# Two evacuation banks instead of three, and the residual put into PSUM ahead of the last products of each norm

**Profile.** How to read it: one execution, slowest core, us unless ns; L and a number is a source line. 1 busy time by engine, 2 the same in 40 slices (tenths; PEclk the granted TensorE clock), 3 DMA queues, 4 the chain that set the end, 5 groups by cost and what they waited for, 6 DMA issues and landing times.

```text
span 315.9 us, 5162 instructions; the slowest of 8 cores (314.7 to 315.9 us)
## 1 busy us (share of the span) xinstructions
PE 305.8 (97%) x1890; PEld 267.9 (85%) x1890; DVE 195.7 (62%) x298; ACT 189.0 (60%) x282; POOL 128.7 (41%) x88
## 2 busy tenths in 40 slices
PE   6999999999999999999999999999999999999991
PEld 6778999998899999889889999888888888888881
DVE  2583556443656453225556337576999988888775
ACT  4564866545636823547455647636987777877630
POOL 4866822638567578663603996940000000000000
PEclk9999999999999999999999999999999999999998
DMA  7998850041873651944234698999999999999401
GB/s 170 314 337 263 250 136 3 1 133 35 193 187 115 127 80 35 240 161 138 99 95 169 172 285 251 305 300 325 313 320 324 342 337 352 297 315 350 146 1 66
DMA packets 18770, 63.85 MB, mean 202 GB/s; under 512 B 2480, under 2 KB 2480, under 8 KB 18744
## 3 DMA queue, kind: packets, MB, share of 16 engines
q1 hardware_dynamic: 18744, 63.51, 66.4%
HBM read 62.94 MB, written 0.56 MB: 201 GB/s over the span
## 4 chain that ended last, share of the span: by engine, by line
PE 94%; DMA 3%; DVE 2%; SPq 1%; issue 0%; ACT 0%; DVEq 0%
PE ps L1182 26%; PE ps L1184 25%; PE ps L1183 25%; PE ps L1369 4%; PE ps L1352 3%; DMA x_raw<-xt 3%; PE ps L1204 3%; PE ps L1320 2%; PE ps L1321 2%; PE ps L1226 1%; PE ps L1203 1%; SPq L642 1%; PE ps L1439 1%; DVE y L972 0%; DVE y L966 0%; PE ps L1404 0%
## 5 line engine op out<-in xcount | busy, mean ns | idle before, releaser
L744 POOL TENSOR_TENSOR w_lo<-raw,w_hi 128x1024 fp32r<-128x1024 f32 (+1 forms) x23 | 55.1, 2410 | 29.1 <-ACT w_hi L790 29.1
L1182 PE MATMUL ps<-w_hi,x_t 128*128 128x256 f32 (+1 forms) x216 | 61.3, 284 | 0.0
L1184 PE MATMUL ps<-w_hi,x_t 128*128 128x256 f32 (+1 forms) x216 | 60.7, 281 | 0.0
L1183 PE MATMUL ps<-w_lo,x_t 128*128 128x256 f32 (+1 forms) x216 | 60.5, 280 | 0.0
L1182 PEld LDWEIGHTS ps<-w_hi,x_t 128*128 128x128 f32 x216 | 40.8, 189 | 0.2
L1183 PEld LDWEIGHTS ps<-w_lo,x_t 128*128 128x128 f32 x216 | 40.8, 189 | 0.2
L1184 PEld LDWEIGHTS ps<-w_hi,x_t 128*128 128x128 f32 x216 | 40.7, 188 | 0.0
L1182 PE MATMUL ps<-x_t,w_hi 128*128 128x512 f32 x96 | 39.4, 411 | 0.7 <-DVE x_t L982 0.7
L1184 PE MATMUL ps<-x_t,w_lo 128*128 128x512 f32 x96 | 37.8, 394 | 0.0
L1183 PE MATMUL ps<-x_t,w_hi 128*128 128x512 f32 x96 | 37.7, 393 | 0.0
L790 ACT ACTIVATE w_hi<-raw 128x1024 fp32r<-128x1024 f32 (+1 forms) x30 | 31.1, 1054 | 10.2 <-PE ps L1184 5.7
(11 more groups left out here) (157 smaller groups left out, 713.9 us busy)
## 6 DMA issues: line engine op xcount, KB each, us to landing
raw<-w_gu SPq DMA_DIRECT2D x15, 512.0 KB, 10.7
raw_late<-w_gu SPq DMA_DIRECT2D x11, 512.0 KB, 7.4
raw<-w_feat SPq DMA_DIRECT2D x10, 512.0 KB, 5.3
raw_last<-w_gu SPq DMA_DIRECT2D x9, 512.0 KB, 9.3
raw_more<-w_gu SPq DMA_DIRECT2D x9, 512.0 KB, 13.2
raw<-w_out SPq DMA_DIRECT2D x8, 512.0 KB, 4.0
raw_late<-w_down SPq DMA_DIRECT2D x8, 512.0 KB, 11.4
raw<-w_q SPq DMA_DIRECT2D x6, 512.0 KB, 6.6
```

The source lines that it names most:

```text
L744: pool.tensor_tensor(lo, raw, hi.bitcast(F32), ALU.subtract).then_inc(lo_pool, 1)
L1182: pe.matmul(dst, w[0], v[0], start=first, stop=False)
L1183: pe.matmul(dst, w[0], v[1], start=False, stop=False)
L1184: return pe.matmul(dst, w[1], v[0], start=False, stop=last)
```

**Old kernel.**

- three runs, us: 336.86 (median), 336.94, 317.71
- the profiled execution's own time, us: 317.72
- its span, slowest core, us: 315.9 (cores 314.7 to 315.9)
- granted TensorE clock, by core: 0.993 to 0.998
- TensorE busy (matmul): 305.8 us, 97%
- VectorE, ScalarE, GpSimd busy: 195.7 us (62%), 189.0 us (60%), 128.7 us (41%)
- the chain that ended last: PE 94%, DMA 3%, DVE 2%, SPq 1%
- 209.7 to 215.6 us (first norm): DVE busy 5.62 of 5.90 us, PE busy with what keeps it warm

**Computes.**

```python
def hybrid_mixer(x, w_in, f_bias, conv_w, w_out, rel_bias):
    proj = x @ w_in
    ...
    out_a = stick_breaking_attention(...)   # 4 heads x 64
    out_b = dilated_window_attention(...)   # 4 heads x 64
    out_c = forgetting_attention(...)       # 4 heads x 64
    out_d = short_gated_conv(cv_b, cv_c, cv_h, conv_w)   # 256 channels
    mixed = jnp.concatenate([...], axis=-1)
    return mixed @ w_out

def swiglu_ffn(x, w_gate, w_up, w_down):
    return (jax.nn.silu(x @ w_gate) * (x @ w_up)) @ w_down

x = layer_norm(DN_ALPHA * x + hybrid_mixer(x, ...), ln1_g, ln1_b)
x = layer_norm(DN_ALPHA * x + swiglu_ffn(x, ...), ln2_g, ln2_b)
```

**Modification.** One of the three banks given out in turn (bank 2) is kept for the second half of the output projection: a product of identities opens it at the start, VectorE puts alpha times the residual into it during the third kind's values (`own`), and the output products are added to it there. The evacuation tasks share banks 0 and 1. The norms' sums stay in PSUM instead of in `y`. The second norm's last two quarters likewise get the residual and the sums so far ahead of the last products. The first norm goes in pieces of 128, 128, 256, 256 and 256 columns, and the turns of the second and third lie inside the first gate products. The table load for Silu goes from behind the third piece's copy to behind the first norm's square root. The gate and up sums of a group alternate between two banks.

```diff
-WARM_START, WARM_LN, WARM_TURNS = 44, 56, (10, 0, 0, 0)
+WARM_START, WARM_LN, WARM_TURN = 40, 38, 6
...
+            if kind == 2 and t == 5:
+                s.append(("own",))
...
-    s += [("o", 6), ("o", 7), ("ln1",), ("x1", 0), ("x1", 1), ("x1lo", 0)]
+    s += [("o", 6), ("o", 7), ("ln1",), ("x1", 0), ("x1", 1), ("x1lo", 0), ("x1", 2), ("x1lo", 1)]
...
-            s += [("gu", 0, 0), ("x1", 2), ("x1lo", 1), ("gu", 0, 1), ("x1", 3), ("x1lo", 2), ("gu", 0, 2),
-                  ("x1lo", 3), ("gu", 0, 3)]
+            s += [("gu", 0, 0), ("x1", 3), ("x1lo", 2), ("gu", 0, 1), ("x1", 4), ("x1lo", 3), ("gu", 0, 2),
+                  ("x1lo", 4), ("gu", 0, 3)]
...
-BANK.update({t: (n + 1) % 3 for n, t in enumerate(t for t in TASKS if t not in BANK)})
-
-O_BANKS = [b for b in range(3) if b != BANK["v", 2, ST - 1]]
+BANK.update({t: (n + 1) % 2 for n, t in enumerate(t for t in TASKS if t not in BANK)})
+
+SUM_BANK = 2
+LAST_V_BANK = BANK["v", 2, ST - 1]
+X1_CHUNKS = [(0, 1), (1, 2), (2, 4), (4, 6), (6, 8)]
+X1_BANKS = [4, 3, 5, 6, 7]
+O_BANKS = [1 - LAST_V_BANK, SUM_BANK]
...
+                    if n == 0:
+
+                        act.activation(table_t[:, :], eps_t[:, :], ACT.Silu)
...
+                elif what == "own":
+
+                    dve.wait_ge(own_loaded, 16)
+                    dve.wait_ge(sum_opened, 1)
+                    dve.tensor_scalar(ps[:, SUM_BANK, :], y[:, HALF:D], ALPHA, None, ALU.mult).then_inc(own_put, 1)
+
                 elif what == "ln1":
-                    sums(O_BANKS, [DONE["o", KC - 2], DONE["o", KC - 1]])
+                    dve.wait_ge(rows_loaded[0], 32)
+                    dve.wait_ge(done, DONE["o", KC - 2])
+                    added(slice(0, HALF), ps[:, O_BANKS[0], :], ps[:, O_BANKS[0], :])
+                    dve.wait_ge(y_added, 1)
+                    dve.bn_stats(stats[:, 0, :], ps[:, O_BANKS[0], :])
+                    dve.wait_ge(done, DONE["o", KC - 1])
+                    chain(dve.bn_stats(stats[:, 1, :], ps[:, SUM_BANK, :]))
+                    dve.bn_aggr(mv[:, :], stats[:, 0:2, :]).then_inc(ln_stats, 1)
...
                     for quarter in range(2):
-                        cols = slice(HALF + quarter * GW, HALF + (quarter + 1) * GW)
                         dve.wait_ge(done, DONE["end", 1 + quarter])
-                        dve.tensor_tensor(y[:, cols], y[:, cols], ps[:, 2 * quarter, 0:GW], ALU.add)\
-                           .then_inc(y_added, 1)
-                        dve.wait_ge(y_added, 5 + quarter)
-                        op = dve.bn_stats(stats[:, 1 + quarter, :], y[:, cols])
+                        op = dve.bn_stats(stats[:, 1 + quarter, :], ps[:, O_BANKS[quarter], 0:GW])
...
+            def opened(sums):
+
+                n = sums.shape[-1] // P
+                pe.matmul(sums, ident_bf[:, :], ident_bf[:, :].unsqueeze(1).broadcast_to([P, n, P]), start=True,
+                          stop=False).then_inc(sum_opened, 1)
...
-                        pe.wait_ge(x1_hi, 1)
-                        pe.matmul(ps[:, 0, :], x[0], w[0], start=True, stop=False)
-                        pe.matmul(ps[:, 0, :], x[0], w[1], start=False, stop=False)
-                        pe.wait_ge(x1_lo, 1)
-                        pe.matmul(ps[:, 0, :], x[1], w[0], start=False, stop=False)
+                        pe.wait_ge(x1_hi, k + 1)
+                        pe.matmul(ps[:, gu_bank(0), :], x[0], w[0], start=k == 0, stop=False)
+                        pe.matmul(ps[:, gu_bank(0), :], x[0], w[1], start=False, stop=False)
+                        x1_turned_piece(k + 1)
+                        pe.wait_ge(x1_lo, k + 1)
+                        op = pe.matmul(ps[:, gu_bank(0), :], x[1], w[0], start=False, stop=False)
```

More of the change, by code:

```diff
@@ L264, in not_before @@
         if u[0] in ("gu", "wd"):
-            return max(steps.index(("x1lo", 3)), min(uses[n]) - 9)
+            return max(steps.index(("x1lo", 4)), min(uses[n]) - 9)
         return -1
@@ L281, in plan @@
         if at >= 0 and u[:2] != ("wv", 0):
-            while steps[min(at + 1, len(steps) - 1)][0] in ("evac", "qrow", "silu", "mix", "mixsplit", "scan", "convsplit", "cum", "norm"):
+            while steps[min(at + 1, len(steps) - 1)][0] in ("evac", "qrow", "silu", "mix", "mixsplit", "scan", "convsplit", "cum", "norm", "own"):
                 at += 1
@@ L472, in pt_bank, with gu_bank, x1_turn @@
             return ps[:, PT_BANK + at if at < 2 else Z_BANK + at - 2, :]
+        def gu_bank(g):
+            return PV_BANK if g % 2 else LAST_V_BANK
+        def x1_turn(part):
+            first, end = X1_CHUNKS[part]
+            return ps[:, X1_BANKS[part], 0:(end - first) * P].rearrange("p (k n) -> p k n", n=P)
         def pt_before(n):
@@ L478, in layer @@
         ps = persistent.enter_context(nc.psum_tensor("ps", [P, 8, HALF], F32))
-        Z_BANK, PT_BANK, PV_BANK, Y_BANK, X1_BANK = 3, 5, 7, 3, 4
+        Z_BANK, PT_BANK, PV_BANK, Y_BANK = 3, 5, 7, 3
         taps = ps[:, Z_BANK, 0:P]
@@ L507, in layer @@
         ht_turned, ht_hi_done, ht_lo_done = sem("ht_turned"), sem("ht_hi_done"), sem("ht_lo_done")
+        sum_opened, own_put = sem("sum_opened"), sem("own_put")
         stored, dve_step = sem("stored"), sem("dve_step")
@@ L688, in _ @@
                         cols = slice(half * HALF, (half + 1) * HALF)
-                        sp.wait_ge(ln_done, 4 + half + 1)
+                        sp.wait_ge(ln_done, len(X1_CHUNKS) + half + 1)
                         sp.dma_start(out[:, cols], y[:, cols]).then_inc(stored, 16)
@@ L902, in _ @@
                     act.wait_ge(x1_turned, part + 1)
[L903 to L908, removed]
+                    act.activation(act_hi[:, slice(*X1_CHUNKS[part]), :], x1_turn(part), ACT.Copy).then_inc(x1_hi, 1)
                 elif what == "silu":
@@ L914, in _ @@
                         act.wait_ge(h_done, g - 1)
-                    act.activation(silu_t[:, g % 2, :], ps[:, g % 3, 0:GW], ACT.Silu).then_inc(silu_done, 1)
+                    act.activation(silu_t[:, g % 2, :], ps[:, gu_bank(g), 0:GW], ACT.Silu).then_inc(silu_done, 1)
                 elif what == "ht":
@@ L941, in add_parts, with added, normalised, shaped @@
                 dve.tensor_tensor(dst, dst, bank[:, n:2 * n], ALU.add).then_inc(evac_lo, 1)
-            def added(cols, bank):
-                dve.scalar_tensor_tensor(out=y[:, cols], in0=y[:, cols], scalar=ALPHA, in1=bank, op0=ALU.mult,
+            def added(cols, bank, into):
+                dve.scalar_tensor_tensor(out=into, in0=y[:, cols], scalar=ALPHA, in1=bank, op0=ALU.mult,
                                          op1=ALU.add).then_inc(y_added, 1)
[L948 to L963, removed]
+            def normalised(n, cols, sums, first):
+                def shaped(t):
+                    return t.rearrange("p (a n) -> p a n", n=GW) if len(sums.shape) == 3 else t
+                g, b = shaped(ln_rows[:, 2 * n, cols]), shaped(ln_rows[:, 2 * n + 1, cols])
                 centred[0] += 1
                 dve.wait_ge(ln_stats, n + 1)
-                dve.scalar_tensor_tensor(out=y[:, cols], in0=y[:, cols], scalar=mv[:, 0:1], in1=g,
+                dve.scalar_tensor_tensor(out=sums, in0=sums, scalar=mv[:, 0:1], in1=g,
                                          op0=ALU.subtract, op1=ALU.mult).then_inc(y_centred, 1)
@@ L971, in normalised @@
                 dve.wait_ge(y_centred, centred[0])
-                dve.scalar_tensor_tensor(out=y[:, cols], in0=y[:, cols], scalar=std[:, 1:2], in1=b,
+                dve.scalar_tensor_tensor(out=shaped(y[:, cols]), in0=sums, scalar=std[:, 1:2], in1=b,
                                          op0=ALU.mult, op1=ALU.add).then_inc(ln_done, 1)
@@ L1124, in _ @@
                                       ALU.subtract).then_inc(last_mix_lo, 1)
+                elif what == "own":
+                    dve.wait_ge(own_loaded, 16)
+                    dve.wait_ge(sum_opened, 1)
+                    dve.tensor_scalar(ps[:, SUM_BANK, :], y[:, HALF:D], ALPHA, None, ALU.mult).then_inc(own_put, 1)
                 elif what == "ln1":
-                    sums(O_BANKS, [DONE["o", KC - 2], DONE["o", KC - 1]])
+                    dve.wait_ge(rows_loaded[0], 32)
[6 more added lines that the diff above has]
+                    dve.bn_aggr(mv[:, :], stats[:, 0:2, :]).then_inc(ln_stats, 1)
                 elif what == "x1":
                     part = a[0]
-                    normalised(0, slice(part * GW, (part + 1) * GW), part == 0)
+                    first, end = X1_CHUNKS[part]
+                    normalised(0, slice(first * P, end * P),
+                               ps[:, O_BANKS[first // 4], first % 4 * P:(first % 4 + end - first) * P], part == 0)
                 elif what == "x1lo":
                     part = a[0]
-                    at = (slice(None), slice(2 * part, 2 * part + 2), slice(None))
+                    at = (slice(None), slice(*X1_CHUNKS[part]), slice(None))
```

(73 more changed lines are left out.)

**Outcome.** Slower: a run takes 4.5% more time than it did.

The changed kernel took 331.76 to 333.25 us in its undisturbed runs, against 317.71 to 317.88 us: the ratio is 1.0453, with a 95% interval of 1.0432 to 1.0473, so it is slower by some 14 us. Each kernel also had two runs, at 337 us before and 348 us after, in which one die showed a lower clock; they stay out. The profiled execution took 331.81 us, its slowest core 329.9 us.

The account below looks back on a forecast made before the run. TensorE, busy 97% of the span, was taken to bound the kernel, so its waits are paid in full: 317.7 + 9.4 (bank waits) + 0.6 (values tiles) - 0.75 (norms) = 327 us, range 322 to 331.

Parts of the forecast that it names:

- longer waits for evacuation banks: At projections given a bank only just filled: together 9.4 us, with 0.6 us more for smaller waits of values tiles.
- a small gain at the norms: VectorE's sums leave the path behind the last output and last down products: 0.75 us gained in all.
- the second values tile: First kind: it gets the first query's bank, ready at 36.22 us, last reader ending at 39.07: 2.9 us wait.
- each of two queries: Second kind's query gets the bank of the key half just before it: 2.4 us; third kind again 2.4 us.
- each of two key halves: Second kind's last key half follows the gated convolution's h in its bank: 0.85 us, again in the third kind.
- values tiles: Smaller waits of values tiles for their banks, put at 0.6 us.
- nothing gave it back: Later readers are not ahead of TensorE's work, so the 9.4 us of bank waits stays.
- 0.3 was to be won: First norm, behind the last output product: of 0.7 us taken from VectorE's path, 0.3 us was counted as remaining.
- three doubts together: First norm: added VectorE instructions, table load of 1.28 us ahead of first copy, later gate products waiting; little of 0.7 us remains.
- forecast as 0.45: Second norm: the last quarter's sum behind the last down product leaves VectorE's path, with its gap 0.45 us.
- The forecast's strongest rival: Evacuations run earlier, later waits shrink by the new ones' cost, only the norms' gain stays: 317.0 us; within 2% chance 0.15.

**Why the prediction was wrong.**

The forecast was 327 us, in a range of 322 to 331, from longer waits for evacuation banks less a small gain at the norms. The direction was right and the size fell short: the kernel took 331.8 to 333.3 us.

**The main cause: giving up one of three evacuation banks.** With banks 0 and 1 in turn, a projection gets a bank that was filled just before it, and TensorE, which sets the end of this kernel, stands until VectorE has read it. With this step alone on the kernel before, the time was 330.7 to 332.2 us (ratio 1.0421); with three banks again and all else of the change kept, it was 1.0035. That is some 13 of the 14 us.

**The waits were forecast at the right places and nearly at the right size.** The forecast read each from the trace before, as the time at which TensorE reached a product against the end of the evacuation that now stands ahead of it: 2.9 us for the second values tile, 2.4 us for each of two queries, 0.85 us for each of two key halves, and 0.6 us for values tiles. The trace after has idle times of 2.66, 2.31 twice, 0.76 and 0.75, and 0.68 us; the products were set back by 2.90, 2.47 twice, 1.00 and 0.99, and 0.87 us. That is 10.7 us against 10.0: nothing gave it back, as was forecast.

**The step that failed: the forecast priced a wait as its length alone.** The missing term is the clock. In or just behind idle waits of 2.3 to 2.7 us the granted clock fell to half: on the slowest core behind the first wait it was 0.50 and 0.52 from 38.9 to 45.2 us, and the products that ran then came 2.7 us later still. Which of the three long waits drew it differed: in the profiled execution every core fell behind one or two of them, core 2 only behind the last (clock 0.989, 327.9 us), core 0 behind the first and the last (0.983, 329.7 us), and none behind the shorter waits. With two banks alone one core escaped it, and took 326.4 us against 327.7 to 328.9 of the others; the half clock cost each of them 1.5 to 1.6 us. With the three waits filled with small products, and nothing else changed, the granted clock was 1.00 on every core from 10 to 320 us and the kernel took 329.2 to 329.9 us, 3 us less: this is shown and not only argued. The Trainium skill, page "TensorE: Matmul & The Clock Gate", section "What's actually happening", names the two levels, 1.2 GHz when idle and 2.4 GHz when busy; the trace agrees, with 0.50 and 1.00.

**The first norm lost 0.73 us where 0.3 was to be won.** The sum taken from VectorE's path did give its 0.7 us: the aggregate of the statistics came 0.74 us earlier behind the last output product. The forecast took 0.4 us off for three doubts together (five pieces in place of four, a table load ahead of the first copy, gate products that wait for later pieces), and this term was too small. The table load of 1.28 us stood ahead of the first copy and held it, and VectorE stood 0.47 us until that copy was done. With three banks and the load put back behind the fourth piece, the first gate product came 0.4 us earlier and so did the first Silu. A larger part was lost behind the first gate product: from there to the second part of the gate it was 3.15 us in place of 1.63, with the load early or late. There the second 128 columns of the gate wait for a turn (their transposition on TensorE) that stands behind the first ones' products (1.18 us from the first ones' first product to theirs, 0.78 before), and the second part of the gate waits for the third piece. This used up more than the whole lead of the first gate product, which was 0.87 us, or 1.27 us with the load late. How much of it is the turn's place and how much the fifth piece was not tried apart.

**The second norm won 0.44 us**, forecast as 0.45.

The terms as measured: 317.8 + 10.7 + 2.7 + 0.7 - 0.4 is 331.5 us, and the profiled execution took 331.8. Of what the forecast fell short, 2.7 us is the clock, 1.0 us the first norm and 0.7 us the length of the waits.

**The forecast's strongest rival**, that the evacuations run earlier and later waits shrink, so that 317.0 us is left, did not happen. Each evacuation kept its distance to the products ahead of it: the three that TensorE waits for first in each kind of place start 0.19 us earlier, 6.32 us later and 8.90 us later than before the change, just as far as those products have moved.

**What to carry to other kernels.**

Before a buffer is taken from a ring, list for each user who holds its buffer just ahead of it after renumbering, and read two times in the trace: when the user is ready and when that buffer's last reader ends. A rotation by count says nothing of this; here five of the six waits could be read off beforehand. Where the waiting engine is TensorE, add to a wait of some 2.5 us the price of a half clock behind it (1.4 to 2.7 us a time here, behind one or two of three such waits on most cores), or fill the wait with products that need nothing.

**What the runs showed of the hardware.**

- In the profiled execution each core of the changed kernel met three idle waits of TensorE of 2.30 to 2.66 us and fell to the half clock in or just behind one or two of them, not the same on all; at the waits of 0.68 to 0.76 us none fell. With two banks alone seven cores fell once and one never. With the waits filled the clock was 1.00 on every core from 10 to 320 us.
- Cores of one program thus differ by what no wait explains: with the same six waits, one core kept its clock and seven lost 1.5 to 1.6 us by the half clock. It differs from run to run as well: core 2 of the changed kernel showed a mean clock of 0.989, 0.997 and 0.984 in three runs. The slowest core sets the time, so a cost that most cores meet is nearly always paid.
- A table load of ScalarE took 1.28 us, and the next instruction began 0.02 us behind it.
